# The causal mask of stick-breaking attention: float32r products in place of bfloat16 ones

**Trace summary.** The page is one execution under the profiler, slowest core; times in us unless marked ns, Lnnn a source line. Parts: engine busy times, 40 slices in busy tenths (PEclk is TensorE's granted clock), DMA queues, the critical chain, the costliest instruction groups (busy, mean ns, idle before and its releaser), DMA issues.

```text
span 1433.1 us, 16882 instructions
## 1 busy us (share of the span) xinstructions
PE 1364.2 (95%) x6255; PEld 1105.4 (77%) x6255; DVE 728.1 (51%) x925; ACT 528.0 (37%) x796; POOL 238.9 (17%) x156
## 2 busy tenths in 40 slices
PE   7888999989999999999889999999979999999997
PEld 5666888866888888888667888888758888888886
DVE  4777555437545544322466565665375454453223
ACT  4466665544332232222343443332443223223112
POOL 0334000023111111000211112222221111110001
PEclk9989999998999999999897999999989999999999
DMA  5311332131333333333121111111313333332231
GB/s 153 111 47 36 81 81 70 34 103 45 112 94 102 88 102 89 92 99 94 53 59 30 58 46 44 44 44 44 92 43 102 101 89 102 90 115 88 89 103 59
DMA packets 187213, 112.08 MB, mean 78 GB/s; under 512 B 8944, under 2 KB 181557, under 8 KB 187166
## 3 DMA queue, kind: packets, MB, share of 16 engines
q1 hardware_dynamic: 185356, 106.68, 25.6%
q0 software_dynamic: 640, 2.10, 0.5%
q10 hardware_dynamic: 1170, 2.66, 0.5%
HBM read 109.30 MB, written 4.74 MB: 80 GB/s over the span
## 4 chain that ended last, share of the span: by engine, by line
PE 86%; DVE 6%; ACT 3%; POOL 2%; issue 2%; DMA 0%; POOLq 0%; DVEq 0%; ACTq 0%; SPq 0%
PE banks L370 27%; PE banks L372 26%; PE banks L371 26%; PE banks L1380 3%; POOL residual L606 1%; DVE w_lo L365 1%; PE banks L1190 1%; PE banks L1330 1%; DVE tf L571 1%; PE banks L403 1%; ACT u_hi L594 1%; ACT probsT_hi L1198 0%; DVE logits L1152 0%; PE banks L1903 0%; PE banks L391 0%
## 5 line engine op out<-in xcount | busy, mean ns | idle before, releaser
L365 DVE TENSOR_TENSOR w_lo<-w_raw,w_hi 128x1024 fp32r<-128x1024 f32 (+2 forms) x200 | 298.1, 1493 | 298.3 <-ACT w_hi L358 298.0
L370 PE MATMUL banks<-u_hi,w_hi 128*128 128x512 f32 x1040 | 417.3, 401 | 26.2 <-DVE u_lo L560 22.5
L372 PE MATMUL banks<-u_hi,w_lo 128*128 128x512 f32 x1040 | 410.5, 395 | 0.0
L371 PE MATMUL banks<-u_lo,w_hi 128*128 128x512 f32 x1040 | 410.5, 395 | 0.0
L358 ACT ACTIVATE w_hi<-w_raw 128x1024 fp32r<-128x1024 f32 (+2 forms) x200 | 206.1, 1031 | 248.6 <-PE banks L372 248.6
L370 PEld LDWEIGHTS banks<-u_hi,w_hi 128*128 128x128 f32 x1040 | 198.6, 191 | 78.0 <-DVE u_lo L560 18.5
L372 PEld LDWEIGHTS banks<-u_hi,w_lo 128*128 128x128 f32 x1040 | 198.3, 191 | 42.8
L371 PEld LDWEIGHTS banks<-u_lo,w_hi 128*128 128x128 f32 x1040 | 198.9, 191 | 40.9 <-issue 1.0
L693 POOL TENSOR_TENSOR up<-up,gate 128x512 f32<-128x512 f32 x44 | 72.6, 1649 | 400.8 <-DVE up L717 364.1
L677 ACT ACTIVATE gate<-gate 128x512 f32<-128x512 f32 x44 | 27.8, 632 | 215.0 <-DVE gate L713 215.0
L1400 POOL TENSOR_TENSOR stick_lo<-stick,stick_hi 128x1280 fp32r<-128x1280 f32 x16 | 56.6, 3537 | 223.5 <-DVE stick_hi L1396 223.5
(11 more groups left out here) (235 smaller groups left out, 1980.8 us busy)
## 6 DMA issues: line engine op xcount, KB each, us to landing
w_raw<-in_ffn_w_gate_up_dram SPq DMA_DIRECT2D x88, 512.0 KB, 3.7
w_raw<-in_ffn_w_down_dram SPq DMA_DIRECT2D x30, 512.0 KB, 3.6
w_raw<-in_sb_w_qkv_dram SPq DMA_DIRECT2D x24, 512.0 KB, 3.8
w_raw<-in_ab_w_in_dram SPq DMA_DIRECT2D x17, 512.0 KB, 3.9
w_raw<-in_ffn_w_down_dram SPq DMA_DIRECT2D x16, 448.0 KB, 3.6
w_raw<-in_ab_w_out_dram SPq DMA_DIRECT2D x8, 512.0 KB, 3.8
w_raw<-in_sb_w_out_dram SPq DMA_DIRECT2D x8, 512.0 KB, 4.5
bias_by_distance<-bias_rows ACTq DMA_DIRECT2D x1, 2560.0 KB
```

The lines of the kernel that those rows point to most:

```text
L365: dve.tensor_tensor(wl[:, c.slot, 0:w], raw[:, c.slot, 0:w], wh[:, c.slot, 0:w].bitcast(F32), ALU.subtract).then_inc(w_lo, 1)
L370: nc.tensor.matmul(o, lh, rh, start=start, stop=False, skip_group_check=True)
L371: nc.tensor.matmul(o, lh, rl, start=False, stop=False, skip_group_check=True)
L372: return nc.tensor.matmul(o, ll, rh, start=False, stop=stop, skip_group_check=True)
```

**Timings so far.**

| what | before |
|---|---|
| time, median of 3 | 1434.46 us |
| profiled execution: its own time, span | 1435.15 us, 1433.1 us |
| mean granted TensorE clock | 0.969 |
| TensorE matmuls busy, whole span | 1364.2 us (95%) |
| TensorE weight loads busy, whole span | 1105.4 us (77%) |
| VectorE, ScalarE busy | 728.1 us (51%), 528.0 us (37%) |
| mask products (L1330), 735 to 990 us | 64, 15.0 us busy, mean 235 ns |
| their bfloat16 weight loads | 64, 6.2 us busy, mean 96 ns |
| float32r weight loads of the scores (L370, L371, L372) | 64 each, mean 191, 198 and 197 ns |
| ScalarE waiting for L1330 | 70.9 us, 16 times |

**Task.**

```python
def stick_breaking_attention(q, k, v):
    ...
    def block(args):
        i, q_b = args
        qpos = i * Q_BLOCK + jnp.arange(Q_BLOCK)
        strict = kpos[None, :] < qpos[:, None]
        z = jnp.einsum('bhqd,bhkd->bhqk', q_b, k).astype(jnp.float32) * scale
        log_beta = jax.nn.log_sigmoid(z)
        log_1m = jnp.where(strict, jax.nn.log_sigmoid(-z), 0.0)
        acc = lax.cumsum(log_1m, axis=3, reverse=True) - log_1m
        w = jnp.where(strict, jnp.exp(log_beta + acc), 0.0)
        return jnp.einsum('bhqk,bhkd->bhqd', w.astype(v.dtype), v)
```

**Modification.** The identity and the triangle are held in float32r instead of bfloat16, and the mask matmul reads these. They are twice as large; in exchange the float32 triangle, from which the constants are built near the start, loses its own tile and lies in the last quarter of `diag`, which is first written after that. The other tiles keep their place, but for `negtri`, `negones` and the two mask operands themselves.

```diff
-        tri_f = sb(ctx, "tri_f", [P, P])
         negtri = sb(ctx, "negtri", [P, P], F32R)
         negones = sb(ctx, "negones", [P, P], F32R)
-        identb = sb(ctx, "identb", [P, P], BF16)
-        big = sb(ctx, "big", [P, P], BF16)
+        identr = sb(ctx, "identr", [P, P], F32R)
+        big = sb(ctx, "big", [P, P], F32R)
...
         diag = sb(ctx, "diag", [P, TT, P])
+        tri_f = diag[:, TT - 1, :]
...
-                mm = nc.tensor.matmul(Z[:, at:at + P], identb[:, :], big[:, :], start=False, stop=False,
+                mm = nc.tensor.matmul(Z[:, at:at + P], identr[:, :], big[:, :], start=False, stop=False,
                                       skip_group_check=True)
...
-            act.activation(identb[:, :], ident[:, :], ACT.Copy)
-            act.activation(big[:, :], tri_f[:, :], ACT.Copy, scale=-NEG).then_inc(tri_r_ready, 1)
+            act.activation(identr[:, :], ident[:, :], ACT.Copy)
+            act.activation(big[:, :], tri_f, ACT.Copy, scale=-NEG).then_inc(tri_r_ready, 1)
```

More of the change, by code:

```diff
@@ L1583, in _ @@
                                     pattern=[[-1, P]], channel_multiplier=1).then_inc(consts_ready, 1)
-            nc.gpsimd.affine_select(out=tri_f[:, :], in_=ones[:, :], compare_op=ALU.is_ge, fill=0.0, base=0,
+            nc.gpsimd.affine_select(out=tri_f, in_=ones[:, :], compare_op=ALU.is_ge, fill=0.0, base=0,
                                     pattern=[[-1, P]], channel_multiplier=1).then_inc(consts_ready, 1)
@@ L1666, in _ @@
             act.wait_ge(consts_ready, 2)
-            act.activation(negtri[:, :], tri_f[:, :], ACT.Copy, scale=-1.0)
+            act.activation(negtri[:, :], tri_f, ACT.Copy, scale=-1.0)
             act.activation(negones[:, :], ones[:, :], ACT.Copy, scale=-1.0)
-            act.activation(identb[:, :], ident[:, :], ACT.Copy)
-            act.activation(big[:, :], tri_f[:, :], ACT.Copy, scale=-NEG).then_inc(tri_r_ready, 1)
+            act.activation(identr[:, :], ident[:, :], ACT.Copy)
+            act.activation(big[:, :], tri_f, ACT.Copy, scale=-NEG).then_inc(tri_r_ready, 1)
             stat_act(act, N_X, None, D)
```

**Outcome.** New time over old: 1.0057, so slower.

The kernel became slower: 1444.06 us, median of 5 runs (1441.36 to 1445.37), against 1434.46 us (1433.29 to 1438.46, 5 runs). The ratio is 1.0057, 95% interval 1.0044 to 1.0071, so 6.3 to 10.2 us; the forecast was 1439.2 us, at most 1442.5.

What follows compares the result with a forecast made beforehand. TensorE was taken to bound the stage; 0.06 us for columns, 0.09 exposed load and 0.08 drain made a step of about 0.23 instead of 0.16 us, 64 times, 4.5 us slower: 1439.2 us, range 1435.0 to 1442.5.

Steps and rivals of the forecast that it cites:

- TensorE bounds the stage: Stick-breaking layer's scores: TensorE's matmuls are busy 250.22 of 255 us, so a mask product's gain or loss reaches the end.
- the rows in use are to blame, not the type: Scores' mask products: going from 64 rows to 128 and back exposes the weight load, with 0.32 us ahead.
- The rival: Mask products: the 0.08 us wait comes from type switching; one type saves 5.1 us against about 3.2, near 1432.5 us.
- the term for one mask product: Each of 64 mask products in the scores: step about 0.23 us instead of 0.16, 0.07 more, 4.5 us in all.
- the exposed load: At a mask product's change of rows: the float32r weight load does not hide behind the matmul before, 0.09 us.
- the drain: Behind each mask product, where the rows in use change: 0.08 us for draining.
- The prediction's upper case: Mask products: 0.10 us more each where the clock is low or the drain doubles, 6.4 us.
- the moved triangle costs nothing: Constants made near the start and the moved triangle: they cost nothing that lies on the path.

**Why the prediction was wrong.**

The direction held, and so did the mechanism in the main: the mask product is the one whose weight load cannot hide, because it uses 128 rows between score products of 64, and a float32r load is twice as long. Two things failed: the size of what one mask product costs, and the rest of the time, to which the prediction gave nothing. The median came out 9.6 us higher than the one before (6.3 to 10.2 us by the ratio), not 4.7. The main cause is the mask products' longer load, a mean of 199 ns for 96, which comes through in the distance from a mask product's start to the next start. Three of a head's four went from 0.16 to 0.26 us, and the fourth from 0.04 to 0.16 us, of which the product behind it gave back 0.03 us. That is 0.39 us per head of 16: 6.2 us at full clock, and 7.0 us with the records at half clock.

- **That TensorE bounds the stage** was right: between 735 and 990 us its matmuls are busy 250 us of 255 before and after, and nothing took up the longer steps.
- **That the rows in use are to blame, not the type**, was right, and is shown. With the mask cut to the 64 rows of the scores, which leaves out the mask of half the keys of each tile, the kernel took 1421.95 us in bfloat16 and 1420.52 us in float32r against 1436.95 us for the kernel before; the waits around three of a head's four mask products were gone in both and the two types cost the same. The rival, in which the 0.08 us ahead of the mask product came from the switch of type and would vanish, falls twice: the changed kernel has one type and still waits 0.33 us from the last score product to the mask product.
- **The step that failed first is the size of the term for one mask product.** The prediction summed 0.06 for the columns, 0.09 for the exposed load and 0.08 for the drain (its name for the wait at a change of rows) to 0.23 us, and subtracted the 0.16 us of bfloat16: 0.07 us each, 4.5 us in all. Measured at full clock, the step is 0.257 us, 0.097 more than in bfloat16. The load's own record grew by about as much (at full clock from 96 to 186 ns), so about its whole extra length came through. The same three terms with bfloat16's shorter load do not explain why its step was already 0.16 us, and how a step divides into load and drain is not shown. The sum also held a change of rows behind all 64. Behind 16 of them there is none, and there the float32r step is 0.16 us. The prediction's upper case of 0.10 us each, 6.4 us, had nearly the right size, but by luck: it named a low clock or a doubled drain, and 0.097 us was measured at full clock.
- **The part that hides nowhere.** With the four mask products of a head put together, four took 0.20 us in bfloat16 and 0.50 us in float32r, and the kernels 1417.88 and 1422.75 us. In a row, the later ones start 0.11 us apart in float32r and 0.06 us in bfloat16. With the 0.03 us that the product behind them gives back, 0.26 of the 0.39 us per head stay although the rows change only twice: behind a product of 128 columns a float32r load is longer than what it could hide behind. The other 0.13 us went with the six changes of rows that this order saves.
- **That the moved triangle costs nothing** was right: alone it gave 1435.34 us, ratio 0.9993 (0.9982 to 1.0005).
- **The second step that failed is that nothing but the mask products was given a price; the rest, about 1 to 3 us, is open.** It is what 6.2 or 7.0 us leave of 8.2 us by the ratio and 9.6 us between the medians, and without it the time would have been inside the range. The granted clock of the changed kernel's five runs was 0.965 to 0.966. The kernel before had 0.965 to 0.970 in 19 runs of 1433.01 to 1439.72 us, the longer the lower. The prediction added to the lower end of what this kernel does by itself, and its range was too narrow for that: the median of these 19, 1436.91 us, and 6.2 us would be 1443.1 us, an estimate already above 1442.5. From the first mask product to the last, the profile of the kernel before, of the changed one and of the one with only the triangle moved show (ns at the least, in the median and at the most; first and last start in us):

```profile
L1330 PE MATMUL banks<-big,identb x64: 229/230/289, 744.0 to 981.1; 128*128 128x128 bf16 x64
L1330 PE MATMUL banks<-big,identr x64: 326/327/474, 740.1 to 984.9; 128*128 128x128 f32 x64
L1330 PE MATMUL banks<-big,identb x64: 229/230/289, 740.3 to 980.8; 128*128 128x128 bf16 x64
```

That is 237.1, 244.8 and 240.5 us. The third has the mask products of the first and took 3.4 us longer over the same work, so not all that the changed kernel's profile lost there comes from the type. Short spells at the lower clock fit both: from 780 us to the last mask product the first profile has one, the second two and the third three, each of 3.4 us, which costs at most 1.7 us, half its length. As an estimate, one spell more leaves 6.0 us of the 7.7 to the mask products of the changed kernel, and two more leave nothing to the moved triangle. Two stretches of the profile after show a spell at the lower clock as it begins behind a head's scores (matmuls, weight loads, VectorE, ScalarE, GpSimd, granted clock, share and GB/s of DMA):

```profile
903.40:906.80 3.40, 3.40 (x16) 2.18 (x15) 0.69 (x1) 0.00 (x0) 0.00 (x0) 1.00 0.82 236
906.90:910.30 3.40, 3.40 (x14) 2.98 (x13) 0.83 (x1) 1.69 (x2) 0.00 (x0) 0.50 0.00 0
```

The clock falls to its lower level, 1.2 GHz, right after a stretch in which TensorE made a head's score and mask products with their waits. Between 780 and 1000 us the changed kernel's profile has three and the one before had one; but the kernel with only the triangle moved had three, and one with each bfloat16 mask product doubled had three. The four kernels with fewer changes of rows had none. One profile of each does not show whether the waits, or the longer steps, bring such spells, and the kernel with only the triangle moved was no slower for its three. So what made the changed kernel's rest in all five runs stays open.

The Trainium skill, page "TensorE: Matmul & The Clock Gate", section "Weight-path perf modes — Fast Weight Load (FWL) and DoubleRow", states that the fast load is on when the number of weights is 128 and the input type is not FP32. The trace agrees with what that would do if float32r counts as FP32: 96 ns for a bfloat16 load of 128 columns, 199 ns for a float32r one.

**What to carry to other kernels.**

In this kernel a weight load's length counted only where nothing long enough ran ahead of it. So look, for a small product between others, at whether the rows in use change and at the start-to-start steps around it: here a product of 512 columns ahead of such a change took 0.32 us to the next start where 0.24 is ordinary, and the load behind the change was exposed, which made float32r dear. Putting the small products of one shape together was worth more (14 us below the kernel before in float32r, 19 in bfloat16) than the type (8 us by the ratio where the products stand apart, 5 put together). Keeping them on the rows of their neighbours gave 15 to 16 us and no difference between the types, but that was measured only on kernels that leave out half of the mask.

**What the runs showed of the hardware that was not expected.**

- What a mask product of 128 rows costs depends on what stands behind it. With score products of 64 rows behind it, its step at full clock was 0.16 us in bfloat16 and 0.26 us in float32r; with the running sums' products of 128 rows behind it, 0.04 and 0.16 us, and the product behind took 0.31 and 0.28 us. The doubled load adds 0.09 to 0.10 us in both places.
- A switch of type on the same rows was not quite free. Behind a bfloat16 mask product of 64 rows the next score product of 384 columns took 0.26 us to the next start, behind a float32r one 0.22 us. That gave back what the shorter step of the bfloat16 product had saved (0.04 against 0.06 us). The bfloat16 load began together with its product (877.01 and 877.02 us), the float32r one 0.23 us ahead of its own (876.66 and 876.89 us).
- A load's time does not follow its rows. Cut from 128 rows to 64, the mask's float32r load stayed at 197 ns (199 before the cut). The Trainium skill, page "TensorE: Matmul & The Clock Gate", section "LDWEIGHTS (loading the stationary operand)", says that "it's the 128 columns that matter", and the trace agrees.
- The Trainium skill, page "TensorE: Matmul & The Clock Gate", section "The mechanism", says of loads that they overlap with running matmuls "only when row_grp differs". The trace does not agree: on the same 64 rows a load of 184 ns lay beside the running product of 512 columns, and the next product started 0.23 us after it; between 64 rows and 128 the step rose to 0.32 us. The measurement decides.
